# The first feed-forward phase takes tiles 0 and 1 in one stage; the sample's rows go with tile 4

### What does this kernel compute?

```python
# x: (rows, 1024); D_FF = 2816; w_in: 1024 x 5376
x = x + 0.5 * rms_norm(swiglu(rms_norm(x, g[0]), f1_g, f1_u, f1_d), g[1])   # F1
h = rms_norm(x, g[2])
q, k, v, u, gv, ga, gb = split(h @ w_in)                                      # M
attn = sliding-window attention with relative bias and sinks (prompt; sample with cached keys)
gm = spatial gating of gelu(u) by layer_norm(gelu(gv))
x = x + rms_norm((sigmoid(ga) * (attn @ w_ba) + sigmoid(gb) * (gm @ w_bg)) @ w_o, g[3])
x = x + 0.5 * rms_norm(swiglu(rms_norm(x, g[4]), f2_g, f2_u, f2_d), g[5])   # F2
# swiglu(x) = (silu(x @ w_gate) * (x @ w_up)) @ w_down
```

### What does the change do?

Stage 0 takes tiles 0 and 1 (`pair`), so the schedule has 23 stages. The gate and up products go in the order of `pair_order`: four feature chunks of tile 0, the same four of tile 1, then both tiles in turn for each chunk; the down products take eight units of 128 rows on each piece. The rows of the next tile (2) are loaded into `xtmp`, laid over two other buffers. The sample goes with tile 4. Six mixer pieces are converted during the first 33 loads. The tables are loaded and prepared in the stage of tile 2, the bias in that of tile 3.

```diff
-        self.first, self.last, self.samp = t == 0, t == NPT - 1, t == 0
-        self.units = ["S", 1, 2, 3, 0] if self.samp else [0, 1, 2, 3]
+SAMP = 4
+        self.pair = len(tiles) == 2
+        self.first, self.last, self.samp = self.t == 0, self.t == NPT - 1, self.t == SAMP
+        self.units = ["S", 1, 2, 3, 0] if self.samp else list(range(4 * len(tiles)))
...
-        out += [Stage("F1", t) for t in grp] + [Stage("M", t) for t in grp]
+        out += [Stage("F1", grp[:2])] + [Stage("F1", (t,)) for t in grp[2:]] + [Stage("M", (t,)) for t in grp]
...
+def pair_order():
+    first = [(fc, q) for q in range(2) for fc in range(LEAD)]
+    return first + [(fc, q) for fc in range(LEAD, 22) for q in range(2)]
+LEAD = 4
...
-PLAN = {1: 5, 2: 5, 3: 5, 4: 5, 5: 5, 6: 4, 7: 4, 8: 4, 9: 4, 10: 4, 11: 4, 12: 5, 13: 4, 14: 4, 15: 4}
+PLAN = {0: 6, 2: 5, 3: 5, 4: 5, 5: 6, 6: 6, 7: 4, 8: 4, 9: 4, 10: 4, 11: 4, 12: 5, 13: 4, 14: 4}
...
+            def pair_gates():          # TensorE
+                for m, (fc, q) in enumerate(PAIR):
+                    if m in (0, LEAD):
+                        for u in range(4):
+                            w.wait_ge("hT", 0, 4 * q + u)
+                    sg = piece(0, fc // 2 * 2)
+                    if m >= 4:
+                        w.wait_ge("silu", 0, m - 4)
+                    fm_group(0, sg, fc % 2, hTs[q], 2 * (m % 4)).then_inc(S["gate"], up("gate", 0, m))
+                    su = piece(0, fc // 2 * 2 + 1)
+                    if m >= 4:
+                        w.wait_ge("act", 0, m - 4)
+                    fm_group(0, su, fc % 2, hTs[q], 2 * (m % 4) + 1).then_inc(S["up"], up("up", 0, m))
...
+            def pair(k):               # VectorE
+                for m, (fc, q) in enumerate(PAIR):
+                    w.wait_ge("silu", k, m)
+                    w.wait_ge("up", k, m)
+                    e.tensor_tensor(out=act_of(q, fc), in0=bank(k, 2 * (m % 4) + 1), in1=sgt[:, m % 2, :],
+                                    op=ALU.mult).then_inc(S["act"], up("act", k, m))
+                    if m == 32:
+                        prenorm_rstd(k + 1)
+                prenorm_gain(k + 1)
+                post_gain(k)
...
-            prenorm_rstd(0)
+            pair_rstd(("pre", 0, "a"), 0)
+            pair_rstd(("pre", 0), 4)
             e.memset(Pb[:], 0.0)
...
             prenorm_gain(0)
...
                 if i == 6:             # GpSimd, beside the 33 loads of fp32 weights
-                    x_load(1)
+                    t = SCHED[1].t
+                    e.dma_start(out=xtmp, in_=xp[t * TT:(t + 1) * TT, :].rearrange("(tt p) d -> p tt d", p=128)).then_inc(
+                        S["xt"], up("xt", by=16))
+                if i >= 12 and i % 4 == 0:
+                    convs = convert(PER + (i - 12) // 4)
...
-            e.dma_start(out=xsb[:, :], in_=xs).then_inc(S["xs"], up("xs", by=16))      # SyncE
             for i3 in range(3):
                 init_load(gcol[:, i3, :], gains[2 * i3, :].rearrange("(kc p) -> p kc", p=128), slow=True, mark="gcol")
+            for tt in range(4):
+                e.dma_start(out=xbuf[:, 1, tt, :], in_=xp[TT + tt * 128:TT + (tt + 1) * 128, :]).then_inc(
+                    S["xi%d" % (4 + tt)], up("xi%d" % (4 + tt), 0, by=16))
```

More of the change, by code:

```diff
@@ L105, in down_parts, with __init__, order @@
     return [(1, [2 + 4 * (j - 6) + i for i in range(4)])]
+SAMP = 4
 class Stage:
-    def __init__(self, ph, t):
-        self.ph, self.t = ph, t
-        self.first, self.last, self.samp = t == 0, t == NPT - 1, t == 0
-        self.units = ["S", 1, 2, 3, 0] if self.samp else [0, 1, 2, 3]
-        self.n = 5 if self.samp else 4
+    def __init__(self, ph, tiles):
+        self.ph, self.t, self.tiles = ph, tiles[0], tiles
+        self.pair = len(tiles) == 2
+        self.first, self.last, self.samp = self.t == 0, self.t == NPT - 1, self.t == SAMP
+        self.units = ["S", 1, 2, 3, 0] if self.samp else list(range(4 * len(tiles)))
+        self.n = len(self.units)
+    def order(self, half):
+        return self.units[4:] + self.units[:4] if self.pair and half else self.units
 TILES = [(0, 1, 2, 3, 4, 5, 6, 7)]
@@ L133, in holder, with follower @@
 def holder(k):
-    done = [i for i in range(k) if SCHED[i].t % 2 == SCHED[k].t % 2]
+    done = [i for i in range(k) if SCHED[i].pair or SCHED[i].t % 2 == SCHED[k].t % 2]
     return done[-1] if done else None
-def follower(k):
-    after = [i for i in range(k + 1, len(SCHED)) if SCHED[i].t % 2 == SCHED[k].t % 2]
-    return after[0] if after and SCHED[after[0]].t != SCHED[k].t else None
+def follower(k, q=0):
+    t = SCHED[k].tiles[q]
+    after = [i for i in range(k + 1, len(SCHED)) if SCHED[i].t % 2 == t % 2]
+    return after[0] if after and SCHED[after[0]].t != t else None
 def fresh(k):
-    return all(s.t != SCHED[k].t for s in SCHED[:k])
+    return all(SCHED[k].t not in s.tiles for s in SCHED[:k])
+def pair_order():
+    first = [(fc, q) for q in range(2) for fc in range(LEAD)]
+    return first + [(fc, q) for fc in range(LEAD, 22) for q in range(2)]
+LEAD = 4
+PAIR = pair_order()
+PAIR_AT = {x: m for m, x in enumerate(PAIR)}
 BATCHES = [(0, 8), (8, 16), (16, 22)]
@@ L304, in build_program @@
         sgt = sb("sgt", [128, 2, 512], F32)
[L305 to L314, removed]
+        var = sb("var", [128, 16], F32)
+        lnv, ssq = var[:, 0:8], var[:, 8:16]
+        pss = sb("pss", [128, 2, 8], F32)
+        rstd = sb("rstd", [128, 16], F32)
+        rln, rpre = rstd[:, 0:8], rstd[:, 8:16]
+        rpost = sb("rpost", [128, 2, 8], F32)
+        nwv = sb("nwv", [128, 16], F32)
+        nwi = sb("nwi", [128, 16], I32)
+        nwy = sb("nwy", [128, 16], I32)
+        nwt = sb("nwt", [128, 16], F32)
         bnst = sb("bnst", [128, 2, 6], F32)
@@ L336, in x_of, with x_in, hb_buf, h_of @@
         def x_of(st, u):
-            return xsb[:, :] if u == "S" else xbuf[:, st.t % 2, u, :]
+            return xsb[:, :] if u == "S" else xbuf[:, (st.t + u // 4) % 2, u % 4, :]
+        def x_in(k, u):
+            return xtmp[:, u, :] if k == 1 else x_of(SCHED[k], u)
+        def hb_buf(u):
+            if u == "S":
+                return hbS[:, :]
+            return hb[:, u, :] if u < 4 else hbB[:, u - 4, :]
+        def h_of(k, u):
+            if u == "S":
+                return hTS[:, :, :]
+            return hTs[(k + u // 4) % 2][:, :, (u % 4) * 128:(u % 4 + 1) * 128]
+        def act_of(q, fc):
+            if q == 0:
+                return act[:, fc, :]
+            return actB[:, fc, :] if fc < 16 else actC[:, fc - 16, :]
         def rows(u):
@@ L373, in earlier @@
         def earlier(k, u):
-            done = [i for i in range(k) if SCHED[i].t == SCHED[k].t]
+            done = [i for i in range(k) if SCHED[k].t in SCHED[i].tiles]
             return done[-1] if done else None
@@ L402, in npt @@
         def npt(k):
-            return 3 if SCHED[k].samp else 5
+            return 3 if SCHED[k].samp or SCHED[k].first else 5
         def pt_buf(k, i):
@@ L434, in piece_done @@
                     fc = i // 2 * 2 + 1
+                    if st.pair:
+                        return "up" if i % 2 else "gate", k, PAIR_AT[fc, 1]
                     if st.samp:
@@ L496, in begin @@
                 half, u = b // 4, b % 4
+                if SCHED[k - 1].pair:
+                    w.wait_ge("ym", k - 1, 1, b ^ 4)
+                    return
                 w.wait_ge("ym", k - 1, half, u)
@@ L553, in fm_sample, with gates @@
                 return ins
+            def pair_gates():
[11 more added lines that the diff above has]
+                    fm_group(0, su, fc % 2, hTs[q], 2 * (m % 4) + 1).then_inc(S["up"], up("up", 0, m))
             def ffn(k):
                 st, hT = SCHED[k], hTs[k % 2]
-                hT_ready(k)
+                if st.pair:
+                    pair_gates()
+                else:
+                    hT_ready(k)
+                    gates(k)
+                downs(k)
+            def gates(k):
+                st, hT = SCHED[k], hTs[k % 2]
                 for j in range(11):
-                    if k == 0 and 7 <= j < 10:
+                    if k == 1 and 7 <= j < 10:
                         init(j - 7)
                     for lc in range(2):
-                        if k == 1 and j >= 7:
+                        if k == 2 and j >= 7:
                             bias_init(2 * (j - 7) + lc)
@@ L591, in ffn @@
                     for half, fcs in down_parts(j):
-                        for u in st.units:
+                        for u in st.order(half):
                             b = post_bank(half, u)
@@ L599, in ffn @@
                                     lhsT = actS[:, fc, :]
+                                elif st.pair:
+                                    w.wait_ge("act", k, PAIR_AT[fc, u // 4])
+                                    lhsT = act_of(u // 4, fc)[:, (u % 4) * 128:(u % 4 + 1) * 128]
                                 else:
@@ L614, in down_bank @@
```

(92 more changed lines are left out.)

128 lines of the change are left out of this document (69 added, 59 removed).

### What did one profiled run look like?

How to read it: one execution, slowest core, us unless ns; L and a number is a source line. 1 busy time by engine, 2 the same in 40 slices (tenths; PEclk the granted TensorE clock), 3 DMA queues, 4 the chain that set the end, 5 groups by cost and what they waited for, 6 DMA issues and landing times.

```text
span 3155.1 us, 48183 instructions; the slowest of 8 cores (3131.3 to 3155.1 us)
## 1 busy us (share of the span) xinstructions
PE 2967.9 (94%) x16050; PEld 1359.1 (43%) x16050; DVE 1383.4 (44%) x2469; ACT 1001.5 (32%) x2014; POOL 388.6 (12%) x421
## 2 busy tenths in 40 slices
PE   3789999999999989999999989999999999999997
PEld 1334444444444444444444434444444444444443
DVE  1213323322332566767767676676332222332322
ACT  2211222222122452644636353454222212222211
POOL 1111000000000012224131322313000000000000
PEclk9899999999999999999999999999999999999998
DMA  9999789789878748897979799797665655665753
GB/s 172 208 217 231 207 222 234 206 213 231 228 197 229 209 132 177 213 234 197 248 180 260 169 237 210 199 217 171 178 217 160 206 170 181 205 220 165 219 178 114
DMA packets 523343, 635.74 MB, mean 201 GB/s; under 512 B 312752, under 2 KB 398368, under 8 KB 523104
## 3 DMA queue, kind: packets, MB, share of 16 engines
q1 hardware_dynamic: 414640, 549.17, 62.6%
q0 software_dynamic: 108464, 83.50, 17.5%
HBM read 552.95 MB, written 98.49 MB: 206 GB/s over the span
## 4 chain that ended last, share of the span: by engine, by line
PE 72%; SPq 8%; DMA 7%; DVE 6%; issue 3%; POOL 2%; ACT 1%; DVEq 0%; POOLq 0%; ACTq 0%
PE ps L544 43%; PE ps L603 18%; PE ps L860 4%; SPq L1647 3%; PE ps L823 3%; SPq L1638 2%; PE ps L770 1%; DMA stmp<-stmp 1%; DMA ring<-f1u 1%; DVE bnst L1298 1%; DMA PT<-Pb 1%; DMA ring<-wsc 1%; POOL bufD L1457 1%; SPq L1619 1%; POOL bufABC L1462 1%
## 5 line engine op out<-in xcount | busy, mean ns | idle before, releaser
L544 PE MATMUL ps<-hT,ring 128*128 128x512 bf16 x7744 | 1729.5, 381 | 78.9 <-DVE hT L1111 44.1
L544 PEld LDWEIGHTS ps<-hT,ring 128*128 128x128 bf16 x7744 | 743.1, 98 | 963.6 <-issue 114.3
L603 PE MATMUL ps<-ring,bufABC 128*128 128x512 bf16 x2816 | 616.5, 380 | 0.7 <-DMA ring<-wsc 0.7
L1200 DVE TENSOR_TENSOR bufABC<-ps,sgt 128x512 bf16<-128x512 f32 x352 | 242.6, 691 | 844.5 <-PE ps L544 816.7
L944 ACT ACTIVATE sgt<-ps 128x512 f32<-128x512 f32 x352 | 209.7, 596 | 951.9 <-PE ps L544 945.2
L603 PEld LDWEIGHTS ps<-ring,bufABC 128*128 128x128 bf16 x2816 | 273.9, 98 | 339.8 <-issue 15.0
L927 ACT ACTIVATE Pb<-ps 128x512 bf16<-128x512 f32 (+1 forms) x198 | 118.2, 597 | 768.7 <-PE ps L603 510.4
L1233 DVE TENSOR_TENSOR ps<-ps,biasT 128x1024 f32<-128x1024 f32 (+2 forms) x136 | 161.3, 1186 | 85.3 <-PE ps L667 80.8
L1128 DVE TENSOR_TENSOR bufD<-ps,gb 128x512 f32<-128x512 f32 x64 | 44.2, 691 | 313.6 <-ACT Pb L927 312.1
L1235 DVE TENSOR_REDUCE smax<-ps 128x4 f32<-128x1024 f32 (+2 forms) x136 | 160.6, 1181 | 14.4 <-DVE ps L1233 0.5
L1111 DVE TENSOR_TENSOR hT<-hT,gcol 128x1024 bf16<-128x1024 bf16 x96 | 120.1, 1297 | 72.0 <-DMA hT<-gvbuf 71.3
(11 more groups left out here) (176 smaller groups left out, 1958.4 us busy)
## 6 DMA issues: line engine op xcount, KB each, us to landing
ring<-wsc SPq DMA_DIRECT2D x759, 512.0 KB, 5.1
xsc<-xbuf SPq DMA_DIRECT2D x56, 512.0 KB, 10.5
wsc<-ring SPq DMA_DIRECT2D x33, 512.0 KB, 8.0
xbuf<-xsc SPq DMA_DIRECT2D x32, 512.0 KB, 7.3
yp<-xbuf POOLq DMA_DIRECT2D x32, 512.0 KB, 6.7
xbuf<-xp SPq DMA_DIRECT2D x28, 512.0 KB, 11.2
xbuf<-xsc POOLq DMA_DIRECT2D x6, 2048.0 KB, 12.5
wsc<-win POOLq DMA_DIRECT2D x17, 512.0 KB, 17.2
```

Source lines behind the costliest of these rows:

```text
L544: ins = e.matmul(out=bank(k, b), lhsT=ring[:, slot, kc * 256 + lc * 128:kc * 256 + (lc + 1) * 128], rhs=rhs[:, kc, :], start=(kc == 0), st ...
L603: ins = e.matmul(out=bank(k, b)[0:rows(u), :], lhsT=lhsT, rhs=ring[:, sd, at + i * 512:at + (i + 1) * 512], start=(fc == 0), stop=(fc == 21))
L1200: e.tensor_tensor(out=act[:, fc, :], in0=bank(k, (fc % 2) * 2 + 1), in1=sgt[:, fc % 2, :], op=ALU.mult).then_inc(S["act"], up("act", k, fc))
```

### What were the times without the change?

| | value |
|---|---|
| median of 3 runs | 3169.01 us (3161.28 to 3675.98) |
| the profiled execution: time, span of its slowest core | 3156.65 us, 3155.1 us |
| granted TensorE clock, the eight cores | 0.981 to 0.986 of full speed |
| busy: TensorE, VectorE, ScalarE, GpSimd | 94%, 44%, 32%, 12% |
| the chain that ended last: TensorE, SyncE's queue, DMA, VectorE | 72%, 8%, 7%, 6% |
| HBM read, written | 552.95 MB, 98.49 MB |

### What happened to the run time?

Run time went down by 0.51%.

| | before | after |
|---|---|---|
| median of 9 runs | 3176.04 us (3160.85 to 3675.98) | 3153.19 us (3145.31 to 3647.77) |
| ratio to before | | 0.9949, 95% interval 0.9928 to 0.9969 |
| profiled execution, span of the slowest core | 3155.1 us (core 3) | 3143.8 us (core 1) |
| granted TensorE clock by core | 0.981 to 0.986 | 0.983 to 0.986 |

The kernel is 0.5% faster, some 16 us. Neither median is of undisturbed runs alone; the ratio is, so it is the number to go by.

The account below looks back on a forecast made before the run. Arriving fp32 weights hold the kernel until the second tile ends. 45 + 228 + 30 = 303 us, plus 25 and 7 run later, is 335 against 359.5; from near 3165 that gives 3140 us, 8 in 10 between 3112 and 3166.

Parts of the forecast that it names:

- The two tiles end at 303 us (start 45, work 228, waits and clock 30): End of the paired tiles 0 and 1: unchanged start, large matmuls, remaining waits and clock loss; 303 us, against 359.5 before.
- The 30 us: Allowance in the paired stage for remaining waits and lower clock, with the software queue already 58.8% filled: 30 us.
- The bias costs 7 us, its eight matmuls: Eight bias matmuls of 0.86 us among the first two tiles' work, not removed but run later: 7 us.
- the 55 us that the pair was to win back: Time in the first two tiles, before the change, lost to waits and to the lower clock behind them: 55 us.
- The sample's 25 us run later in stages bound by TensorE: The sample's 352 small and 44 large matmuls aren't removed from the first tiles' work but run later: 25 us.
- The baseline of 359.5 us: End of tile 1's 176 down products in the kernel before, from their start at 321.56 us: near 359.5 us.
- Nothing changes in M and F2: Mixer and F2 stages: only the first stages can give anything back, so the sum has no term for these.
- The strongest way to the other side: Queue full with added conversions, every piece waits: the pair loses 95 us or more, time 3210 us; no separate chance given.

### Why was the prediction right in direction and wrong in size?

The forecast was 25 us less, to 3140 us; the ratio says 16 us less (0.9949, 0.9928 to 0.9969), and in the two profiled executions the last output matmuls end 13 us apart, in the mean of the cores.

**The main cause.** The measured gain is two effects against each other: about 33 us won by taking tiles 0 and 1 in one stage, so that each fp32 weight piece serves both, and 17 us lost because the sample went to a stage where TensorE has no idle time to hide it. With the sample alone moved to tile 4 the kernel took 1.0054 of the time before, and the changed kernel takes 0.990 of that one.

What the shared pieces save is waiting. Before, TensorE in tile 0's stage used each fp32 piece for one tile and waited for the pieces: 35.9 us on the profiled core, 33.6 in the mean of the eight, and moving the 18 small loads of tables to a later place on SyncE's queue left it so (37.8 us, time within 0.1%). With two tiles on each piece a slot is needed again only after twice the work; the loads take as long as before (20.0 us to land against 20.2, mean of all), and the wait is 1.6 us, 3.1 in the mean. With the evictions put first and the small loads back at the early place in SyncE's order it is 0.6 to 6.5 us on the eight cores.

The end of the second tile comes from 356.2 to 299.2 us, mean of eight cores, in part because work left these stages, and that work and what else changed give 44 us back: the sample's matmuls cost 21.5 us in tile 4's stage, tile 3's stage with the bias grew by 15.8, tile 2's with the tables by 2.3, the mixer by 3.8, and 0.6 elsewhere.

Point by point:

- *The two tiles end at 303 us (start 45, work 228, waits and clock 30).* They ended at 299.2: first matmul at 48.1, stage 251.1, so waits and clock took 23.1 us. The sum held by luck, its inside didn't hold. The start was 3 us later. The 30 us were meant for waits at the ring behind a full queue; the ring took 1.6 us, 3.1 in the mean of the cores, and 16.7, 14.6 in the mean, went to a wait that the forecast hadn't seen: VectorE, which works in program order, stood at tile 2's late transposes ahead of the evictions, while the eight units of 128 rows filled the eight banks of PSUM. With the first half's evictions put ahead the kernel took 0.9914 of before, and the stage 15.5 us less on six cores. There the two tiles end near 284 us (start at 48.3, stage 235.6), 19 us under the forecast. The Trainium skill, page "PSUM — Partial Sum Buffer", section "Engine vs sequencer instructions", says that the queues of ScalarE, VectorE and GpSimd are strictly first in, first out; the trace agrees, with idle times of 33.3, 6.1, 3.3 and 5.5 us in front of the four gain products and no eviction between them.
- *The bias costs 7 us, its eight matmuls.* This is the step that failed, the term of the sum that was furthest off. Tile 3's stage grew by 15.8 us. The forecast counted its matmuls and put the waits around it into the 55 us that the pair was to win back; but its two 1 MB loads delay ring pieces in either place (one wait of 4.7 to 8.0 us on the eight cores in tile 3's stage), and tile 1's stage had carried much the same cost before (128.9 us against 114.0, 14.9 us). With one head of eight loaded, tile 3's stage took 122.4 us instead of 129.8. So about 8 of the 55 us that the forecast took for lost were never the pair's to win: they moved with the bias. The tables' 2.3 us in tile 2's stage weren't in the sum at all.
- *The sample's 25 us run later in stages bound by TensorE.* Right in kind, and 21.5 us in size. That it had been nearly free shows with the sample alone moved: tile 0's stage lost 2.9 us of 184.0, and the waits for weights filled the room.
- *The baseline of 359.5 us.* It came from the slowest core; the mean of the eight is 356.2, 3.3 us less to win from.
- *Nothing changes in M and F2.* F2 changed by 0.3 us. M grew by 3.8 us; its stages scatter by several us between cores and executions, and this part wasn't separated.

The differences add up: 24.5 us were forecast; the baseline takes 3.3 off, the two tiles' earlier end gives 3.8 back, the work moved later takes 39.6 instead of 32 (7.6 off), M and the rest take 4.4: 13.0. Against the 16 us of the ratio that is a difference of two single executions, in which stages of M alone scatter by several us.

*The strongest way to the other side*, a queue so full that every piece waits, didn't come: the six conversions and the extra rows took the software queue from 58.8 to 61.6% of the first 320 us, and the waits still fell.

### What carries over to other kernels?

Where a stage waits for arriving weights, split its loss by the term that each wait belongs to before forecasting what more reuse wins: a wait behind a load that merely moves will move with it, and work that was hidden in the waits (here 21.5 us of a sample) costs its full time once it goes to a stage bound by TensorE. When a stage grows until it fills all of PSUM, look at what the evicting engine has in front of the first eviction: here a product that waited for a late transfer there cost TensorE 16.7 us, and turning two calls around took the ratio from 0.9949 to 0.9914.

### What did the runs show of the hardware?

The granted clock isn't always at one of its two levels. In the kernel with the evictions first, core 6 waited 7.0 us for a ring piece, fell to 1.2 GHz for 6.8 us, and then ran at 0.81 from 123 to 286 us, though TensorE was busy all the time; core 7 did the same, and the other six cores didn't. Core 4, of the same die, waited 5.6 us at the same place and fell to 1.2 GHz for 6.8 us too, and was at full clock again behind it. Stretches of core 6, and of core 0 under it:

```profile
200.00:240.00 40.00, 39.74 (x151) 16.53 (x152) 5.53 (x8) 8.74 (x12) 7.14 (x9) 0.81 1.05 158
```

```profile
200.00:240.00 40.00, 39.79 (x183) 18.15 (x186) 1.73 (x3) 1.64 (x4) 9.68 (x13) 1.00 1.50 143
```

In the same 40 us core 6 recorded 151 matmuls and core 0 183, so the level is real: it made the stage of cores 6 and 7 some 32 us longer (267.8 us against 235.6). The Trainium skill, page "TensorE: Matmul & The Clock Gate", section "Seeing it yourself", states a third state of 13/16 beside half and full rate, set for a whole die by a peak-current limit. The trace agrees in the level (0.81) and differs in the reach: cores 4 and 5 of the same die didn't have it, and the measurement decides. Nothing in these runs tells what set it.
